# Products of weights with weights ahead of the tile pairs of a two-block network

**Profiler page.** The page is one execution under the profiler, slowest core; times in us unless marked ns, Lnnn a source line. Parts: engine busy times, 40 slices in busy tenths (PEclk is TensorE's granted clock), DMA queues, the critical chain, the costliest instruction groups (busy, mean ns, idle before and its releaser), DMA issues.

```text
span 2140.2 us, 35433 instructions
## 1 busy us (share of the span) xinstructions
PE 2112.1 (99%) x14998; PEld 1926.2 (90%) x14998; DVE 1429.1 (67%) x2066; ACT 902.0 (42%) x1066; POOL 18.7 (1%) x36
## 2 busy tenths in 40 slices
PE   9999999999999999999999999999999999999998
PEld 8998999999989989999899768888788889999996
DVE  4566878675566557876865777887666456665665
ACT  4434466343343334474434362222444344443442
POOL 0000000000000000000000000000000000000000
PEclk9999999999999999999999999999999999999999
DMA  8655555666466554555576522222212232332331
GB/s 344 229 192 197 197 197 207 230 253 243 180 264 251 205 196 180 189 187 213 221 241 211 189 99 79 79 79 79 79 40 79 89 118 80 119 118 79 119 119 60
DMA packets 29005, 349.56 MB, mean 163 GB/s; under 512 B 2992, under 2 KB 5424, under 8 KB 8368
## 3 DMA queue, kind: packets, MB, share of 16 engines
q1 hardware_dynamic: 24672, 313.42, 39.7%
q0 software_dynamic: 4176, 33.89, 4.1%
HBM read 346.24 MB, written 1.05 MB: 162 GB/s over the span
## 4 chain that ended last, share of the span: by engine, by line
PE 92%; DVE 4%; ACT 2%; DVEq 1%; issue 1%; ACTq 0%
PE banks L790 12%; PE banks L785 12%; PE banks L786 12%; PE banks L932 12%; PE banks L1020 8%; PE banks L1096 6%; PE banks L1095 6%; PE banks L1099 6%; PE banks L1114 2%; PE banks L1110 2%; PE banks L1111 2%; PE banks L1292 2%; PE banks L1291 2%; PE banks L1293 2%; PE banks L802 2%; PE banks L888 1%
## 5 line engine op out<-in xcount | busy, mean ns | idle before, releaser
L2125 DVE TENSOR_TENSOR w_lo<-ring,w_hi 128x2048 fp32r<-128x2048 f32 x290 | 661.9, 2290 | 385.7 <-ACT w_hi L1536 381.7
L1536 ACT ACTIVATE w_hi<-ring 128x2048 fp32r<-128x2048 f32 x290 | 555.9, 1918 | 669.4 <-PE banks L790 442.2
L785 PE MATMUL banks<-x_hi,w_hi 128*128 128x256 f32 x2112 | 494.3, 277 | 0.5 <-ACT w_hi L1536 0.5
L786 PE MATMUL banks<-x_lo,w_hi 128*128 128x256 f32 x2112 | 493.0, 276 | 0.0
L785 PEld LDWEIGHTS banks<-x_hi,w_hi 128*128 128x128 f32 x2112 | 396.7, 188 | 1.5 <-issue 1.5
L786 PEld LDWEIGHTS banks<-x_lo,w_hi 128*128 128x128 f32 x2112 | 396.7, 188 | 0.0
L790 PE MATMUL banks<-x_hi,w_lo 128*128 128x256 f32 x2112 | 283.1, 276 | 0.9 <-DVE w_lo L2125 0.9
L790 PEld LDWEIGHTS banks<-x_hi,w_lo 128*128 128x128 f32 x2112 | 259.5, 188 | 1.3 <-DVE w_lo L2125 1.3
L1095 PE MATMUL banks<-x_hi,w_hi 128*128 128x512 f32 (+1 forms) x656 | 231.6, 366 | 0.0
L1096 PE MATMUL banks<-x_lo,w_hi 128*128 128x512 f32 (+1 forms) x656 | 224.9, 356 | 0.0
L1573 ACT ACTIVATE arena<-banks 128x512 f32<-128x512 f32 (+5 forms) x178 | 79.8, 471 | 281.3 <-PE banks L1099 164.0
(11 more groups left out here) (380 smaller groups left out, 2808.5 us busy)
## 6 DMA issues: line engine op xcount, KB each, us to landing
ring<-weights SPq DMA_DIRECT2D x147, 2048.0 KB, 7.8
arena<-mods POOLq DMA_DIRECT2D x11, 2048.0 KB, 11.5
bcast<-lnrows POOLq DMA_DIRECT2D x12, 512.0 KB, 5.0
ring<-weights SPq DMA_DIRECT2D x2, 1024.0 KB, 10.0
filt_sb<-filt POOLq DMA_DIRECT2D x2, 609.0 KB, 20.2
xrow<-x SPq DMA_DIRECT2D x1, 1024.0 KB, 5.2
arena<-hy_consts POOLq DMA_DIRECT2D x1, 1024.0 KB, 12.6
xrow<-ctx_rows POOLq DMA_DIRECT2D x1, 1024.0 KB, 5.9
```

The costliest lines, as they stand in the source:

```text
L785: nc.tensor.matmul(out, hi[:, k, t * P:(t + 1) * P], x_h[:, k, :], start=k == 0, stop=False)
L786: nc.tensor.matmul(out, hi[:, k, t * P:(t + 1) * P], x_l[:, k, :], start=False, stop=False)
L1536: nc.scalar.activation(hi, raw, ACT.Copy).then_inc(w_hi_done, 1)
L2125: v.tensor_tensor(lo, raw, hi.bitcast(F32), ALU.subtract).then_inc(w_lo_done, 1)
```

**Old kernel.**

| | us |
|---|---|
| time, median of 2 runs | 2141.45 |
| time of the profiled execution | 2142.02 |
| span of the profiled execution | 2140.2 |
| TensorE (PE) busy | 2112.1 (99%) |
| weight loads (PEld) busy | 1926.2 (90%) |
| VectorE (DVE) busy | 1429.1 (67%) |
| ScalarE (ACT) busy | 902.0 (42%) |
| mean granted TensorE clock, share of full | 0.996 |
| chain that ended last, share on PE | 92% |

**Reference program.**

```python
def swiglu(x, w1, w2):
    g, u = jnp.split(x @ w1, 2, axis=-1)
    return (jax.nn.silu(g) * u) @ w2

def hybrid_mixer(x, w_in, ...):
    proj = x @ w_in
    b_gate, c_gate, v, x_r, y_r, g_logits = jnp.split(proj, SPLITS, axis=-1)
    y_a = (b_gate * causal_depthwise_conv(c_gate * v, sc_w, SHORT_CONV_K)) @ w_out_conv
    ...                                   # gates and a linear recurrence give h
    y_b = (h * jax.nn.gelu(y_r)) @ w_out_rnn
    g_a, g_b = jnp.split(jax.nn.sigmoid(g_logits + b_merge), 2, axis=-1)
    return (g_a * y_a + g_b * y_b) @ w_o

def first_block(x, ...):
    for l in range(DEPTH):                # DEPTH = 2
        x = layer_norm(ALPHA * x + 0.5 * swiglu(x, ffn_w1[l, 0], ffn_w2[l, 0]), ...)
        x = layer_norm(ALPHA * x + hybrid_mixer(x, ...), ...)
        x = layer_norm(ALPHA * x + 0.5 * swiglu(x, ffn_w1[l, 1], ffn_w2[l, 1]), ...)
    return x

def reference(x, ...):
    return second_block(first_block(x, ...), ...)
```

**Patch.** The two leads are gone. Instead the first half of every pair but the split ones begins with `times` products of the pair's first 128x128 weights (`hi[:, 0, 0:P]`) with the first `cols_n` columns of the same half's high weights (`own`), both read from `w_hi`. They are written to the bank that the pair's tiles then overwrite. In the mixers one product of the weights with the first `lead` columns of the features follows. The form depends on the stage: 4 of 256 columns and 2 of 256 in layer 0's up projections, 2 of 512 and 1 of 512 in layer 1's, 1 of 512 and a lead of 16 in layer 0's mixer, 1 of 512 and a lead of 64 in layer 1's.

```diff
-UP_LEADS = {(0, 0, MOD_AT + 3): 64, (1, 1, 1): 16}
+GRID_PRODUCTS = {(0, 0): (4, 256, 0), (0, 1): (2, 256, 0), (1, 0): (2, 512, 0), (1, 1): (1, 512, 0)}
+MIXER_PRODUCTS = ((1, 512, 16), (1, 512, 64))
...
-            def columns_half(l, x_h, x_l, *key, lead=0):
+            def columns_half(l, x_h, x_l, *key, grid=None):
...
-                if lead:
-                    nc.tensor.matmul(banks[:, b, 0:lead], hi[:, 0, 0:P], x_h[:, 0, 0:lead], start=True, stop=True)
+                if grid is not None:
+                    times, cols_n, lead = grid
+                    own = hi[:, 0:2, :].rearrange("p k n -> p (k n)")
+                    for _ in range(times):
+                        nc.tensor.matmul(banks[:, b, 0:cols_n], hi[:, 0, 0:P], own[:, 0:cols_n], start=True, stop=True)
+                    if lead:
+                        nc.tensor.matmul(banks[:, b, 0:lead], hi[:, 0, 0:P], x_h[:, 0, 0:lead], start=True, stop=True)
...
-            def pair(l, x_h, x_l, *key, split=None, lead=0):
+            def pair(l, x_h, x_l, *key, split=None):
...
+                grid = GRID_PRODUCTS[l, key[1]] if key[0] == "up" else MIXER_PRODUCTS[l]
                 for side in range(2):
-                    columns_half(l, x_h, x_l, *key, side, lead=0 if side else lead)
+                    columns_half(l, x_h, x_l, *key, side, grid=None if side else grid)
...
-                    pair(l, x_hi, x_lo, "up", f, j, split=None if j else l * 3 + 2 * f,
-                         lead=UP_LEADS.get((l, f, j), 0))
+                    pair(l, x_hi, x_lo, "up", f, j, split=None if j else l * 3 + 2 * f)
```

**Estimate beforehand.** TensorE, busy 99% of the span, was taken to bound the kernel. 2141.5 + 25 for added products - 1.7 for regained tiles - 30.5 for shorter matmul distances gave 2134 us, range 2106 to 2168 us.

**After the run.** New time over old: 1.0191, so slower.

The change makes the kernel slower: 2186.02 us, the median of two runs (2185.84 and 2186.20), against 2141.45 us. The ratio on record is 1.0191, with a 95% interval from 1.0161 to 1.0220. It isn't the quotient of these two medians, which is 1.0208: executions of the kernel before spread, 13 later ones from 2139.88 to 2152.32 us with a median of 2145.53, and against that median the change is at 1.0189. The profiled execution has a span of 2184.0 us, 43.8 us longer than before.

A forecast was written before the change was run, and what follows sets the result against it.

The forecast's parts named there:

- TensorE bounds the kernel: Whole kernel: TensorE is busy 99% of the span, so added products lengthen the path and only shorter matmul distances cut it.
- The price of the products: In 74 pairs: added products cost 25 us together, 13.6 us in the up stages and 11.4 us in the mixers.
- there are two levels: In the pairs: matmul distances have levels, 113.3 and 117.7 ns, lasting until something between the pairs shifts them.
- The reason given: In the pairs: added products reading both operands from the weights' buffer were expected to shift the levels; no separate size.
- one more step of the size seen, 4.3 ns: In the 74 pairs: an estimated shortening of the distance over 7104 matmuls, gaining 30.5 us.
- The 272 cycles: In the pairs: 113.3 ns are 272 cycles for 256 columns, so there is room below.
- the forecast's own sentence that no row showed less than 113.3 ns: In the pairs: if 113.3 ns is the floor, added products are paid in full and the time is 2165 us.
- The regain of 1.7 us: In the stretch from 518 to about 562 us: 16 slower tiles regain 0.105 us each, for certain.
- the ways to the other side: Ways the forecast could fail in the pairs: 113.3 ns as floor, 2165 us, or a fall to 117.7 ns, about 2195 us.
- the price at 113.3 ns throughout: In the pairs: no gain in distance and added products paid in full, 2165 us; called the strongest way to the other side.
- The price at 117.7 ns throughout: In the pairs: if they fell to the slower matmul distance, about 2195 us.

**Why the prediction was wrong.**

The main cause of the slowdown is the added products, in two parts. Of the 43.8 us by which the profiled span grew, 26.3 us are the products' own time on an engine that was busy 99% already, and 19.2 us come from the pairs behind them, which run more often at the slower of two levels (together 1.7 us too many, of which 0.9 us are delays that other short products caused before too). A level is a steady distance from one matmul's start to the next, and a tile is 24 matmuls: with the change 197 of the 296 tiles ran at 117.8 ns a matmul, against 18 before, and the others at 113.3 ns. With the products taken out again (and the old leads too) the kernel took 1.0005 times what it took before (0.9986 to 1.0025).

- That TensorE bounds the kernel was right. It was busy 99% of the span before and after, and its busy time grew by 44.9 us, the span by 43.8 us.
- The price of the products was right in the main: 25 us forecast, 26.7 us measured, 14.8 us of it in the up projections (13.6 forecast) and 11.9 us in the mixers (11.4 forecast, leads included). From start to start the products take only 23.9 us; a lead takes 0.03 us by that count, and the other 0.08 us of its forecast 0.11 us fall on the matmul behind it.
- That there are two levels, and that products put between the pairs shift them, was right too: letting the same products read the weights from 192 bytes further on moved the count of slow tiles from 197 to 26. The reason given, that both operands come from the weights' buffer, was not: products that read the features instead, from their 17th column on, left 176 slow tiles.
- The step that failed is the gain: the forecast took it that a shift would shorten the distance by "one more step of the size seen, 4.3 ns", over the 7104 matmuls of the pairs. 30.5 us were forecast as a gain, and 19.2 us were lost to slower tiles. No trace has a level below 113.3 ns. Over the kernel before, the kernel after and six variants, no tile ran below 113.26 ns a matmul. The kernel before stood at the lower level in 278 of 296 tiles of its trace, so a shift could only go up. The 272 cycles that 113.3 ns make at 2.4 GHz for 256 columns were read as room, but nothing in the rows had shown that any of it could be had; the forecast's own sentence that no row showed less than 113.3 ns was the better evidence.
- The regain of 1.7 us, called certain, in the stretch of layer 0's second up projection that was slow before didn't come either: that stage had 16 slow tiles before and 20 after. There the added products switch the level at each pair, so every other pair is slow.
- Of the ways to the other side, the price at 113.3 ns throughout (2165 us) is close to what the kernel does with the same products started at the 49th column of the weights: 2169.84 us, with 26 slow tiles. The price at 117.7 ns throughout (2195 us) was closest to the change itself, which is slow in two tiles of three. The range, up to 2168 us, left out this case that the forecast had priced.

Which level follows the added products depends on where their moving operand (the one whose columns stream through) starts within 256 bytes, for the three places tried, and not on the buffer that it is read from. Weights and features gave, by the remainder of that start's byte address divided by 256: at 160, 197 and 176 slow tiles; at 224, 133 and 136; at 96, 26 and 59. The place doesn't act alone. At each place some form of the products switches the level, and another leads to one level whatever it was before; at 96 some keep it. The level also changes at short products for the second block and where TensorE waits for the low weights: a kernel with neither added products nor leads had 98 slow tiles in one execution, at 2150.99 us, and the stretch with the first 33 of them began at such a wait, of 0.51 us. The two leads that the change also took away had no part in the time that could be measured, to within 0.25%.

The Trainium skill, in "TensorE: Matmul & The Clock Gate", section "Wait — 56ns, not 53.3ns?", states that back-to-back matmuls of N columns at full clock start N / 2.4 GHz plus about 2.5 ns apart. By that, 256 columns would take 109.2 ns (an estimate from the page), about where the forecast's further step would have ended (109.0 ns). These float32 streams don't agree: 113.3 ns for 256 columns, and 226.7 ns for 512 in the down projection, so the excess over N / 2.4 GHz doubles with the columns and isn't a fixed cost of a matmul.

What stays open: why one form of the products switches the level and another keeps it. Two products of 512 columns left layer 1's first up projection at the lower level in 32 of 40 tiles, while one such product kept the last up projection at the upper one in 36 of 40. The fourth place in steps of 64 bytes, remainder 32, wasn't tried. Nor was the place of the pairs' own operands moved (weights at 160, features at 96), so it isn't shown whether the place counts by itself or by its distance from theirs. The counts are of one execution for each kernel, and executions of one kernel differ: the times of the eight runs at remainder 224 (2177.66 to 2184.18 us) don't overlap with those of the five at 96 (2168.68 to 2176.62 us), but the three at 160 (2181.99 to 2186.20 us) overlap with those at 224. That distinction rests on the patterns in the traces.

**What to carry to other kernels.**

On an engine that is busy 99% of the time, an added instruction must pay for itself, so before adding one to reach a better state, look in the trace whether a better state than the present one exists at all, and how much of the time the kernel spends outside it: here 18 tiles of 296, worth 1.9 us, against 26 us of added work. One trace isn't enough for that: a kernel that differs from the one before only in two short products had 98 slow tiles in its profiled execution. Where equal matmuls run at two distances, count tiles by distance from their start times; mean durations hide it (280 ns with the change against 277 ns before, for the first of the three products). If products have to be put in between, where their moving operand starts is worth a trial: moving it by 192 bytes, with nothing else changed, took the slow tiles from 197 to 26.

**What the runs showed of the hardware.**

- Equal streams of float32 matmuls run at either of two steady distances, 113.3 or 117.8 ns for 256 columns, with the same instructions, no waits and the granted clock at 1.00. The level holds from tile to tile until something else is put in or TensorE waits; without added products it held for all 40 tiles of a stage in one profiled execution. A wait of 0.51 us was enough to change it, and two short products changed it from fast to slow in one execution and from slow to fast in another.
- After a group of added products the stream settles within a few matmuls: in one place 120, 122 and 116 ns, then 113 to 114 ns. Behind a short product the first distance is longer: 196 to 203 ns in all 34 tiles behind leads of 16 and 64 columns.
- Which level follows depends on the start of the inserted product's moving operand within 256 bytes (remainders 96, 160 and 224 gave 26 to 59, 176 to 197, and 133 to 136 slow tiles), on the number and width of the products and on the level before, not on the buffer (the same level with either behind 344 of the 352 groups that can be compared).
- Streams of 512 columns run at 226.7 ns a matmul in the down projections, and in a stretch of the second block's second layer, at 2000.6 us in the trace of before, at 233.0 ns, the mean of 23 distances that alternate between 230 and 236 ns.
